# A transformer kernel with 64 routed experts: routing, shared expert and expert loads in another order

## The edit

- The split of the tokens (`tok`, high and low part) moves to the arena, which is free once the block's input is formed, and the gathered rows `xg` take the place of the transposed tokens. ScalarE splits the tokens before the shared expert is done, VectorE in four half steps between the rounds of routing.
- VectorE chooses the experts of both token blocks step by step in turn, with temporaries of their own, not one block after the other.
- ScalarE copies the shared down weight (`hi_down`) ahead of the sigmoid of the scores instead of behind it; GpSimd instead of VectorE forms its low part.
- TensorE does the rounds of routing between quarters of the shared gate and up products. The shared transpose (`turn`) moves behind the first four gathers, the shared down product behind turn 0's gate and up products.
- SyncE waits for the shared down product only ahead of load 1's down tiles, and issues load 2's gate and up ahead of them. At a Q turn one down tile of the first load goes ahead of the second load's gate and up, where it went behind.

```diff
--- before.py
+++ after.py
@@ -116,6 +116,24 @@
 TURN_OF = [t for t, (_, places, _, _, _) in enumerate(TURNS) for _ in range(len(places) // 2)]
 
 
+def load_order():
+
+    loads = []
+    for kind, places, load, _, _ in TURNS[1:]:
+        loads += [("gate_up", load, None), ("down", load, 0)]
+        if kind == "Q":
+            loads.append(("gate_up", load + 1, None))
+        loads.append(("down", load, 1))
+        if kind == "Q":
+            loads += [("down", load + 1, 0), ("down", load + 1, 1)]
+    second = loads.index(("gate_up", 2, None))
+    loads.insert(1, loads.pop(second))
+    return loads
+
+
+LOADS = load_order()
+
+
 def at(const, it, per):
 
     return const if it is None else it * per + const
@@ -175,7 +193,8 @@
         mod_rows, c_bc = lay(at_end - 4 * 4 * T, at_end, F32, ("mod_rows", [P, 512]), ("c_bc", [P, DC, 32]))
         ring, = lay(ring_at, ring_end, F32, ("ring", [P, 2, 6 * UNIT]))
         y_hi, y_lo = lay(h_end - 4 * TB * D, h_end, F32R, ("y_hi", [P, D]), ("y_lo", [P, D]))
-        xg, = lay(arena_at, arena_at + 16 * 1024, F32, ("xg", [P, 2, DC, 4 * ROWS]))
+        xg, = lay(at_end - 20 * 1024, at_end - 4 * 1024, F32, ("xg", [P, 2, DC, 4 * ROWS]))
+        tok = lay(arena_at, arena_at + 16 * 1024, F32R, ("tok_hi", [P, TB, DC, P]), ("tok_lo", [P, TB, DC, P]))
         pick, = lay(arena_at + 16 * 1024, arena_at + 20 * 1024, F32R, ("pick", [P, 2, TB, 4 * ROWS]))
         pickT, = lay(att_at, att_at + 2 * 1024, F32R, ("pickT", [P, 2, T]))
         (rows_in, row_of, row_big, w_row_of, w_plain, w_four, by_expert, a_t, place, od) = lay(
...
@@ -581,14 +597,12 @@
                         sp.dma_start(ring[:, load % 2, at_:at_ + UNIT], one_row(n, pair[j], DC))\
                             .then_inc(landed_gu[load % 2], 16)
 
-            def load_pair_down(load, pair):
+            def load_down_of(load, j, expert):
 
                 if load >= 2:
                     sp.wait_ge(y_ps, 4 * (TURN_OF[load - 2] + 1))
-                for j in range(2):
-                    at_ = (4 + j) * UNIT
-                    sp.dma_start(ring[:, load % 2, at_:at_ + UNIT], one_row("w_down_e", pair[j], 2))\
-                        .then_inc(landed_dn[load % 2], 16)
+                at_ = (4 + j) * UNIT
+                sp.dma_start(ring[:, load % 2, at_:at_ + UNIT], one_row("w_down_e", expert, 2)).then_inc(landed_dn[load % 2], 16)
 
             def ff_stream(w_gu, w_down):
                 def gate_up(s, it):
@@ -612,16 +626,22 @@
             sp.wait_ge(M.lo_g, 2 * G_SH + 2)
             load_gate_up(0, (0, 1))
             sp.wait_ge(M.lo_d, D_SH + 1)
-            load_pair_down(0, (0, 1))
+            for j in range(2):
+                load_down_of(0, j, j)
             sp.wait_ge(M.used_g, 2 * G_SH + 2)
-            sp.wait_ge(M.used_d, D_SH + 2)
             sp.wait_ge(ordered, 1)
-            for _, places, load, _, _ in TURNS[1:]:
-                ids = [sp.value_load(order_i[0:1, i:i + 1], min_val=0, max_val=E - 1) for i in places]
-                for k in range(len(places) // 2):
-                    load_gate_up(load + k, ids[2 * k:2 * k + 2])
-                for k in range(len(places) // 2):
-                    load_pair_down(load + k, ids[2 * k:2 * k + 2])
+            ids = {}
+            for what, load, j in LOADS:
+                if load not in ids:
+                    places = TURNS[TURN_OF[load]][1]
+                    part = places[:2] if load == TURNS[TURN_OF[load]][2] else places[2:]
+                    ids[load] = [sp.value_load(order_i[0:1, i:i + 1], min_val=0, max_val=E - 1) for i in part]
+                if what == "gate_up":
+                    load_gate_up(load, ids[load])
+                else:
+                    if load == 1:
+                        sp.wait_ge(M.used_d, D_SH + 2)
+                    load_down_of(load, j, ids[load][j])
 
             def over():
                 sp.wait_ge(summed, N_TURN)
@@ -751,6 +771,8 @@
             pool.wait_ge(in_["n1"], 16)
             pool.dma_start(n_dram, n_one.unsqueeze(0).to_broadcast([64, NH, NR])).then_inc(in_["nw"], 16)
             block_roots(1)
+            pool.wait_ge(M.hi_d, D_SH + 1)
+            pool.tensor_tensor(d_lo[:, :], raw_d[:, D_SH % 2, :], d_hi[:, :].bitcast(F32), ALU.subtract).then_inc(M.lo_d, 1)
             double_roots()
 
             pool.wait_ge(in_["nb"], 256)
@@ -892,12 +914,8 @@
                         split_hi(g0 + s + 2, 1, True, it, S=S)
 
             def sparse_phase():
-                hi_gated(D_SH)
                 act.wait_ge(rt_pos, 2)
-                act.activation(by_expert[:, :], bank(5)[:, 0:2 * P], ACT.Copy).then_inc(rt_sc, 1)
-                act.wait_ge(M.used_g, 2 * G_SH + 2)
-                for b in range(TB):
-                    act.activation(tok[0][:, b, :, :], h_chunks[:, b, :, :], ACT.Copy).then_inc(tok_hi, 1)
+                act.activation(by_expert[:, :], bank(6)[:, 0:2 * P], ACT.Copy).then_inc(rt_sc, 1)
 
                 def gathered(n):
 
@@ -925,7 +943,7 @@
                         gathered(2 * s + 5)
 
                 act.wait_ge(rt_pos, 3)
-                by_place = bank(6)[:, 0:P].rearrange("p (b e) -> p b e", b=TB)
+                by_place = bank(6)[:, 2 * P:3 * P].rearrange("p (b e) -> p b e", b=TB)
                 small_end = FIRST_SMALL + 4 * N_QUAD
                 for b in range(TB):
                     w = by_place[:, b, :]
@@ -939,9 +957,15 @@
                     ins = act.activation(w_four[:, b, N_QUAD:N_FOUR, 3], w[:, small_end:FIRST_SMALL + N_SMALL], ACT.Copy)
                 ins.then_inc(rt_sc, 1)
 
+                act.wait_ge(M.used_g, 2 * G_SH + 2)
+                for b in range(TB):
+                    act.activation(silu[:, b, :], bank(4 + b)[:, 0:FF], ACT.Silu).then_inc(M.silu_done, 1)
                 gathered(0)
                 gathered(2)
+                hi_gated(D_SH)
                 for s in range(N_TURN):
+                    if s == 0:
+                        act.wait_ge(M.gated, 2)
                     body(s)
                 rows_down(N_TURN - 1)
 
@@ -1104,12 +1128,12 @@
             transposed(2)
             split_hi(G_SH, 1, True)
 
+            hi_down(D_SH)
             act.wait_ge(rt_ps, 1)
             act.activation(score_t, bank(7)[0:E, 0:T], ACT.Sigmoid).then_inc(rt_sc, 1)
-            hi_down(D_SH)
-            act.wait_ge(M.used_g, 2 * G_SH + 2)
             for b in range(TB):
-                act.activation(silu[:, b, :], bank(4 + b)[:, 0:FF], ACT.Silu).then_inc(M.silu_done, 1)
+                act.wait_ge(h_ready, 4 + b + 1)
+                act.activation(tok[0][:, b, :, :], h_chunks[:, b, :, :], ACT.Copy).then_inc(tok_hi, 1)
             sparse_phase()
 
             def over():
@@ -1333,7 +1357,7 @@
                 def gathered(n):
 
                     dve.wait_ge(ga_ps, n + 1)
-                    dve.tensor_copy(xg_pair(n), fill_bank(n)).then_inc(xg_first, 1)
+                    dve.tensor_copy(xg_pair(n), fill_bank(n)).then_inc(xg_rest, 1)
 
                 def row_weight(s):
 
@@ -1393,11 +1417,12 @@
                         pick_rows(s // 2 + 2)
 
                 gathered(1)
+                pick_rows(1)
                 gathered(3)
-                row_weight(0)
-                pick_rows(1)
+                lo_gated(D_SH)
                 rows_beyond()
                 rows_of_big()
+                row_weight(0)
                 for s in range(N_TURN):
                     body(s)
                 rows_down(N_TURN - 1)
@@ -1641,39 +1666,87 @@
             def weight(b):
                 return rt[:, (10 + b) * E:(11 + b) * E]
 
-            def route(b):
-                sc = bank(7)[:, T + b * E:T + (b + 1) * E]
-                ch, cm, sel = (rt[:, i * E:(i + 1) * E] for i in (2, 3, 4))
-                top2 = rt[:, 5 * E:6 * E]
-                gs, m8, gr = rt[:, 6 * E:6 * E + 12], rt[:, 6 * E + 16:6 * E + 24], rt[:, 6 * E + 32:6 * E + 44]
-                pen, tot = rt[:, 7 * E:7 * E + 8], rt[:, 7 * E + 8:7 * E + 10]
-                link(dve.tensor_tensor(ch, sc, rbias, ALU.add))
+            def tmp(b, i, n=E):
+                t = area(28, 6 * E) if b else rt[:, 2 * E:8 * E]
+                return t[:, i * E:i * E + n]
+
+            def small_tmp(b, i, at_, n):
+                return tmp(b, i)[:, at_:at_ + n]
+
+            def scores(b):
+                return bank(7)[:, T + b * E:T + (b + 1) * E]
+
+            def both(step):
+
+                for b in range(TB):
+                    ins = step(b)
+                link(ins)
+
+            def choice(b):
+                return dve.tensor_tensor(tmp(b, 0), scores(b), rbias, ALU.add)
+
+            def tops(b):
                 for i in range(NGRP):
-                    ins = dve.max(top2[:, 8 * i:8 * i + 8], ch[:, 8 * i:8 * i + 8])
-                link(ins)
-                t3 = top2.rearrange("p (g k) -> p g k", g=NGRP)
-                dve.tensor_tensor(gs[:, 0:8].unsqueeze(2), t3[:, :, 0:1], t3[:, :, 1:2], ALU.add)
```

(174 more changed lines are left out.)

14 lines of the change are left out of this document (removed).

## The computation

```python
def moe_ffn(xt, w_router, router_bias, w_gate_e, w_up_e, w_down_e, w_gate_sh, w_up_sh, w_down_sh):
    scores = sigmoid(xt @ w_router)                    # 256 tokens x 64 experts
    choice = scores + router_bias
    # 8 groups of 8 experts: a group counts by its two best; the best groups stay
    # in them the best experts by choice; weights = their scores, normed, times 2.5
    ...
    # per expert: its rows only
    ye = swiglu(xt[rows], w_gate_e[e], w_up_e[e], w_down_e[e]) * wr[:, None]
    ...
    return routed + swiglu(xt, w_gate_sh, w_up_sh, w_down_sh)

def swiglu(x, w_gate, w_up, w_down):
    return (silu(x @ w_gate) * (x @ w_up)) @ w_down
```

## Baseline

| | before |
|---|---|
| time, median of 3 | 1350.91 us (1350.15 to 1354.35) |
| the profiled execution's own time | 1351.17 us, span 1349.4 us |
| TensorE busy | 1214.6 us (90%) |
| VectorE, ScalarE, GpSimd busy | 554.2, 452.0, 45.6 us |
| transfers | 360.03 MB, mean 267 GB/s |
| mean granted TensorE clock | 0.954 |
| expert turns, of the chain that ended last | L2120 (gate, up) 16%, L2145 (down) 5%, L2097 (gather) 3%, L2157 (scatter) 3% |
| waits for expert weights on that chain | `ring<-in_w_up_e` 6% |
| TensorE idle ahead of L2120 | 41.6 us |

### Its profile

The page is one execution under the profiler, slowest core; times in us unless marked ns, Lnnn a source line. Parts: engine busy times, 40 slices in busy tenths (PEclk is TensorE's granted clock), DMA queues, the critical chain, the costliest instruction groups (busy, mean ns, idle before and its releaser), DMA issues.

```text
span 1349.4 us, 16311 instructions
## 1 busy us (share of the span) xinstructions
PE 1214.6 (90%) x6501; PEld 841.4 (62%) x6504; DVE 554.2 (41%) x805; ACT 452.0 (33%) x657; POOL 45.6 (3%) x66
## 2 busy tenths in 40 slices
PE   3799999879799789969999869999989988899998
PEld 0677677765344335424554328888879866688886
DVE  0545545674111112211121146464456654544444
ACT  1345445242111112201222134444445544444443
POOL 1000000000000000000000020020010001000000
PEclk9799999979899889979999979999999978899999
DMA  9986565548999999999999996555525106355540
GB/s 345 374 292 241 217 222 185 209 165 331 376 422 420 393 422 421 421 387 422 421 421 421 417 331 196 187 187 187 198 100 187 63 1 210 122 199 189 187 152 32
DMA packets 115087, 360.03 MB, mean 267 GB/s; under 512 B 14995, under 2 KB 62404, under 8 KB 83980
## 3 DMA queue, kind: packets, MB, share of 16 engines
q1 hardware_dynamic: 113360, 352.71, 69.1%
q10 hardware_dynamic: 1340, 2.94, 0.6%
q0 software_dynamic: 320, 3.46, 0.6%
HBM read 355.89 MB, written 4.50 MB: 267 GB/s over the span
## 4 chain that ended last, share of the span: by engine, by line
PE 80%; DMA 9%; DVE 5%; ACT 3%; issue 1%; POOL 1%; SPq 1%; ACTq 0%; DVEq 0%; POOLq 0%
PE bank L1943 30%; PE bank L2120 16%; PE bank L2047 9%; DMA ring<-in_w_up_e 6%; PE bank L2145 5%; PE bank L1994 5%; PE bank L2097 3%; PE bank L2157 3%; DMA att<-in_buckets 1%; PE bank L2212 1%; DMA raw_g<-in_w_in 1%; PE bank L1959 1%; PE bank L2234 1%; DVE g_lo L1243 1%; PE bank L2036 1%
## 5 line engine op out<-in xcount | busy, mean ns | idle before, releaser
L1243 DVE TENSOR_TENSOR g_lo<-raw_g,g_hi 128x2048 fp32r<-128x2048 f32 (+2 forms) x88 | 201.8, 2295 | 119.1 <-ACT g_hi L798 62.4
L2120 PE MATMUL bank<-ring,xg 128*64 128x512 f32 (+1 forms) x1152 | 211.9, 636 | 41.6 <-DMA ring<-in_w_up_e 41.6
L1943 PE MATMUL bank<-g_hi,xt_hi 128*128 128x512 f32 (+1 forms) x592 | 240.1, 406 | 5.8 <-DVE xt_lo L1859 2.2
L1943 PE MATMUL bank<-g_hi,xt_lo 128*128 128x512 f32 (+1 forms) x592 | 232.7, 393 | 0.0
L1943 PE MATMUL bank<-g_lo,xt_hi 128*128 128x512 f32 (+1 forms) x592 | 232.4, 392 | 0.0
L2120 PEld LDWEIGHTS bank<-ring,xg 128*64 128x64 f32 (+1 forms) x1152 | 65.6, 133 | 184.5 <-issue 184.5
L1943 PEld LDWEIGHTS bank<-g_hi,xt_hi 128*128 128x128 f32 x592 | 113.0, 191 | 35.7 <-issue 10.2
L1943 PEld LDWEIGHTS bank<-g_hi,xt_lo 128*128 128x128 f32 x592 | 112.6, 190 | 24.1
L1943 PEld LDWEIGHTS bank<-g_lo,xt_hi 128*128 128x128 f32 x592 | 112.9, 191 | 21.2
L2145 PE MATMUL bank<-ring,a_t 128*64 128x512 f32 (+1 forms) x576 | 102.2, 597 | 1.4 <-DVE pickT L1346 0.9
L1388 DVE SCALAR_TENSOR_TENSOR arena<-arena,w_row_of,bank 128x256 f32<-128x256 f32 x28 | 13.5, 481 | 218.4 <-ACT arena L918 214.3
(11 more groups left out here) (347 smaller groups left out, 1579.9 us busy)
## 6 DMA issues: line engine op xcount, KB each, us to landing
ring<-in_w_gate_e SPq DMA_DIRECT2D x64, 1024.0 KB, 12.5
ring<-in_w_up_e SPq DMA_DIRECT2D x64, 1024.0 KB, 16.5
ring<-in_w_down_e SPq DMA_DIRECT2D x64, 1024.0 KB, 15.5
raw_g<-in_ffn_w_gu SPq DMA_DIRECT2D x44, 1024.0 KB, 8.5
raw_g<-in_w_in SPq DMA_DIRECT2D x26, 1024.0 KB, 7.0
raw_d<-in_ffn_w_down SPq DMA_DIRECT2D x22, 1024.0 KB, 4.9
ada_d<-in_w_ada SPq DMA_DIRECT2D x16, 1024.0 KB, 5.0
raw_g<-in_w_out SPq DMA_DIRECT2D x8, 1024.0 KB, 5.1
```

The costliest lines, as they stand in the source:

```text
L1243: dve.tensor_tensor(lo, raw, hi.bitcast(F32), ALU.subtract).then_inc(S.lo_g, 1)
L1943: last = pe.matmul(out_, src[s][:, c, b * P:(b + 1) * P], w((g_hi, g_lo)[m], i), start=start and i == 0 and k == 0, stop=stop and i == len ...
L2120: last = pe.matmul(bank(4)[r, :].rearrange("p (g n) -> p g n", g=2), xg[:, s // 2 % 2, c, at_:at_ + r.stop - r.start], gate_up_raw(pair, j ...
```

## Forecast, written ahead of the run

TensorE and the queue of expert weights were taken to bind each other. Front about 0, plus 0, 2, 2 and 1 us at the four four-expert turns, summed to +5 us: 1356 us, range 1347 to 1361.

## On the chip

New time over old: 1.008, so slower.

| | before | after |
|---|---|---|
| time, median of 5 | 1350.91 us (1349.43 to 1354.35) | 1362.33 us (1361.29 to 1364.85) |
| ratio | | 1.008, 95% interval 1.006 to 1.0099 |
| profiled execution, span | 1349.4 us | 1359.5 us |
| granted TensorE clock | 0.954 | 0.951 |

The account below looks back on a forecast made before the run.

Parts of the forecast that it names:

- the front: Around routing: 2.2 us winnable, about 2.3 lost to the sigmoid, perhaps 1 lost to small steps and 1 regained; about 0.
- the three later four-expert turns: Expert stage after the first four-expert turn: the two middle turns lose about 2 us each, the last about 1.
- The tile delays the turn by 2.5 us: Four-expert turns: one 1.05 MB down tile ahead of the second gate and up load delays load and turn 2.5 us.
- Two us each at the middle turns, about 1 at the last: Later four-expert turns: about 2 us lost at each middle one, about 1 at the last, which has almost no backlog.
- Nothing at the first such turn: First four-expert turn: it follows routing, so the queue has a hole for the early down tile; loss 0.
- The loss by the sigmoid: Front: ScalarE's 1.92 us weight copy precedes the sigmoid that transposes and routing await; about 2.3 us of new idle time.
- The gain: Around routing TensorE was busy 14.29 of 16.50 us; only these 2.2 us can be won, the shared down product being moved.

## Review

### Why the prediction had the direction right and the size wrong

It forecast 1356 us, 5 us slower; the kernel took 1362.33, 11.4 us slower and outside the range of 1347 to 1361. Two terms of its sum failed: the front, put at 0, cost 5.4 us, and half of that came from work on GpSimd that the sum did not name; the three later four-expert turns, put at 5 us together, cost 7.4.

**The main cause.** At a turn with four experts both halves of the ring must be full, and TensorE waits for the gate and up of the second load. The change sends one down tile, 1.05 MB, ahead of it. Ahead of turn 8 the queue of expert weights ran at 422 to 426 GB/s and had no hole to fill, so each such turn begins later by that tile's transfer. Behind the turn's load the queue is then empty for longer, because the next load may only be issued when the turn has used its half: that is the same loss seen from the other side, so nothing is regained. Put alone into the kernel before, this order took 1363.48 us (ratio 1.0087); with two tiles ahead 1371.98 (1.015), so the loss goes by the bytes. Undone in the changed kernel it gave back 5 us (1357.22). In the traces it is 7.4 of the 12.3 us lost up to turn 27; nearly all the rest, 5.4 us, is lost in the front, to a late sigmoid and to a GpSimd instruction.

**Step by step:**

- *The tile delays the turn by 2.5 us.* The mechanism was right and the number too: from one four-expert turn to the next, 98.6, 113.6 and 188.1 us became 101.1, 116.1 and 190.6. The Trainium skill (DMA: Bandwidth & Descriptors, section "Queues, rings and completion order") says that each DMA engine consumes descriptors in ring order. The runs agree: what was issued first was served first, with 2.4 to 2.6 us per tile put ahead, where 1.05 MB at 421 GB/s are 2.5.
- *Two us each at the middle turns, about 1 at the last.* Mis-sized: each cost the tile's full 2.5 us. The step assumed that the queue had small holes there, larger where the backlog had shrunk. There were none to speak of: in the 28 us ahead of turn 15 of the kernel before the queue moved 418 to 426 GB/s, and ahead of turn 27 418, 426, 379, 426 and 425 GB/s in five successive stretches of 4 to 4.7 us, so the tile could hide 0.4 us at most. From the end of one four-expert turn's products to the start of the next one's, the three turns cost 7.4 us, not 5.
- *Nothing at the first such turn.* Right for the changed kernel (turn 1 to turn 2 took 19.85 us, before 20.19), but not because of routing alone. The change also issues load 1's gate and up 23.8 us ahead of turn 1, where it was 18.3, and in the 2.5 us behind the issue of the load that turn 2 waits for the queue was down to 144 GB/s: there the tile found its hole. Put alone into the kernel before, the order found the queue at 412 GB/s at that place and delayed turn 2 by 2.75 us.
- *The front: 2.3 us lost to the late sigmoid, 2.2 won from idle time, about 0 in sum.* This step failed; it cost 5.4 us. The loss by the sigmoid was right: with the sigmoid put ahead of ScalarE's copy of the weight, on top of VectorE forming the low part, turn 1 came 2.48 us sooner. The gain did not come: turn 0 could start 5.7 us sooner, but the shared down product (5.57 us of matmuls) moved behind it, and with both faults of the front mended turn 1 began at 42.47 us after the zeroed sums against 42.21 before. The idle time was not won but changed its place: between the zeroed sums and turn 0 TensorE then waited 0.67 us for the choice of the experts, 0.85 for `rows_in`, 1.02 for the split tokens and 0.35 more, 2.9 us together, where it had waited 2.1. VectorE's choice itself did get shorter, 6.2 us where it took 8.2, but TensorE now comes to it after half as many shared products.
- *What the sum left out: GpSimd.* The low part of the shared down weight moved from VectorE (2.3 us) to GpSimd (4.64 us), and the forecast did not name it. But it overlapped VectorE's choice of the experts: an 8-element sum of two SBUF operands took 2.43 us instead of 0.17 and ended with GpSimd's instruction. TensorE then waited 2.93 us for the choice, which was done 12.0 us after the zeroed sums. With the low part back on VectorE the sum took 0.17 us, the choice was done at 9.9 us and turn 1 came 2.67 us sooner. The Trainium skill (SBUF — State Buffer, section "SBUF: two separate sides") calls this an exclusive lock: a VectorE instruction with two SBUF inputs and a GpSimd instruction that reads SBUF share ports, and the one that starts first holds them to its end. The trace agrees: the sum that read one operand from PSUM ran in 0.36 us for two blocks in the middle of the same GpSimd instruction, the maxima with a single input ran too, and the first one with both operands in SBUF stood until 291.2, where GpSimd's instruction ended.

**The account.** In the traces: front 5.4 us (late sigmoid 2.5, GpSimd 2.7, rest 0.3), the tile ahead of turns 8, 15 and 27 7.4, turn 1 to 2 −0.3, and the own gate and up products of turns 2, 8 and 15 −0.2 (behind their waits they run at a varying granted clock: 8.77, 8.50 and 9.35 us at 0.81, 0.83 and 0.75 against 9.60, 8.39 and 8.83 at 0.73, 0.84 and 0.80), together 12.3 up to turn 27; 1.4 more behind the experts. That last piece stays open: behind turn 27 the eight traces differ between 572.55 and 574.07 us without an order by edit, and no run isolates it. Against the median's growth of 11.4 us stand 13.7 in this one execution's trace.

**The parts do not add up.** The order of loads alone costs 0.87% in the kernel before, but undoing it in the changed kernel gives back only about 0.35% (1.008 to 1.0045), and mending the front alone about 0.25% (1.008 to 1.0055). One reason is shown: the order alone delayed turn 2 by 2.75 us (0.2%), while in the changed kernel the tile cost turn 2 nothing. A late front is not made good at the later four-expert turns, for their distances are the same with it and with the front mended (101.06, 116.09 and 190.56 against 101.16, 116.02 and 190.96 us). In the one trace with the front mended the products of turns 2, 8 and 15 took 1.6 us longer than in that of the changed kernel, at a lower granted clock; no run shows whether that goes with the edit. The intervals of the ratios, about 0.15% to either side, leave room for the rest. With all three undone (the order of loads, the low part on GpSimd, the copy ahead of the sigmoid) the kernel took 1351.64 us, ratio 0.9997 (0.9983 to 1.0012). What else the change does, the earlier token split and first loads, the interleaved choice, routing between the shared products and the shared down product behind turn 0, neither helps nor hurts beyond that interval once the old order is back.

### What to carry to other kernels

Where one queue feeds a ring and a consumer now and then needs both halves at once, what is sent ahead of the load that it waits for costs its full transfer each time, unless the queue has a hole there; what is sent behind it fills the queue while the consumer holds the ring. Read the queue's GB/s in the few microseconds ahead of the landing: only a dip there is a hole that an early transfer can fill. Work moved to GpSimd because it is idle must be priced by which VectorE instructions with two SBUF operands run during it, above all in a chain of tiny steps.

### What the hardware showed that was not expected

- An instruction of VectorE over 8 elements took 2.43 us beside GpSimd's subtraction of 128 x 2048 (4.64 us), and 0.17 us without it, while a sum with one PSUM operand and maxima over one SBUF operand ran beside it unhindered (0.36 us for two sums and 1.19 us for 16 maxima, with GpSimd's instruction beside them and without).
- In eight traces the distance between two four-expert turns, 100 to 190 us long, repeats to within 0.7 us for a given number of tiles ahead (98.64 to 99.35, 113.61 to 113.70, 188.06 to 188.25 with none), although TensorE is busy all through the normal turns between them and their clock and waits differ. The queue sets it, as an estimate from this case's rows shows: with the old order 39.8, 46.1 and 77.6 MB of weights lie between two such turns (7, 8 and 13 pairs of gate and up at 4.19 MB, 5, 6 and 11 of down at 2.10), which at 421 GB/s take 94.6, 109.6 and 184.3 us, and 98.6, 113.6 and 188.1 were measured; no run splits the 4 us left over. What TensorE loses in between comes off its wait at the next four-expert turn: with one tile ahead that wait was anything from 9.50 to 10.90 us at turn 8.
- A stretch of six products at 0.63 to 0.80 us instead of 0.39 (granted clock 0.50, the lower of its two levels), about 1.3 us longer together, does not stay in its place. The changed kernel's front had it behind the 2.93 us wait for the choice in one execution; in another, with only the later order of loads different, it stood behind the 2.33 us wait for the sigmoid as well, and the wait for the choice fell to 1.46 us. Turn 1 began at 47.62 and 47.63 us: what was slow ahead of a wait came off that wait.
